# Expert-weight prefetches and one weight split moved to other places in a one-core hybrid decoder kernel

## The chip, the cores and the metric

The kernel runs on one core of a Trainium2 chip. The metric is the device time of one execution in microseconds. Every engine (TensorE or PE, VectorE or DVE, ScalarE or ACT, GpSimd or POOL, and SyncE or SP, which issues most of the DMAs) runs its own instruction list in order, and they wait for one another by semaphores.

## What the reference computes

544 tokens (a prompt of 512 and 8 samples of 4) of width 1024 go through one layer: a mixer with three gated branches, then a mixture of 32 experts, then a last norm. Cut to what matters here:

```python
h = rms_norm(x) @ w_in                      # pool | u | v | conv a | conv gate | 3 * 1024 gates
ya, yb, yc = pool_branch(...), sgu_branch(...), conv_branch(...)
merged = ga * (ya @ wb_pool) + gb * (yb @ wb_sgu) + gc * (yc @ wb_conv)
x = x + merged @ w_out
grp = argmax(softmax(xn @ w_group)); expert = top 2 of the 8 in that group
y[token] += gate * ((silu(xb @ w_gate_e[e]) * (xb @ w_up_e[e])) @ w_down_e[e])
out = rms_norm(x + y)
```

## The kernel before

All products of the mixer are made from a high and a low part of each operand. For a tile of weights, SP loads it (`load(n)`), ScalarE rounds it into its high part (`cast(n)`, L869), VectorE subtracts to get the low part (`low(n)`, L1081), and PE multiplies: three matmuls of 272 columns for each of 8 (gate tiles) or 4 (branch tiles) steps and both halves of the tokens. The tiles pass through a ring of four slots; `load(n)` waits until the product that used the slot is made (semaphore `product`, or `half_rows`), so a gate or branch tile is loaded about four tiles ahead. A gate tile has 512 KB, a branch tile 256 KB. The four tiles of the output product, called out (i, s), have 1 MB each and take two slots each.

The last mixer stage is a loop over the branches b = 0, 1, 2 and the eight column tiles j: gate (b, j), then branch (b, j). ScalarE makes the sigmoid of the gate (`take_gate`), VectorE multiplies and adds to `merged` (`merge`). For b = 2 the merged tile is split too: `high_merged` on ScalarE (L962), `low_merged` on VectorE (L1253). The output product's first token chunk waits tile by tile for `merged_low` (L687). After it x is added, the routing is worked out (logits, softmax, top 2, places of the tokens, mostly on VectorE), and ScalarE writes the normalised rows `xn2`, which SP stores to DRAM (`xn2_rows`) and POOL gathers from there for each expert (L1534).

The expert weights are 96 pieces of 2 MB, three to an expert (gate, up, down). They go into ten slots of SBUF, called `room`, which cover the memory that the mixer used, so each piece can be loaded only when what lay there is dead. Ten are loaded ahead: piece 0 early, 1 and 2 during b = 2, 3 and 4 during the output product, 5 to 9 after it. Piece 10 and all later ones wait until an earlier expert has given back its slot (`gu_done`, `dn_done`). The order of SP's list is written out by hand, and everything that stands behind a wait of SP is issued after it.

Of the kernel before, what the change touches and what calls it, by code (L numbers as in the profile page):

```python
# [13 lines left out]
P = 128  # L14
# [3 lines left out]
KW = W // P  # L18
SEQ = 512
NSEQ, STEP = 8, 4  # L20
NS = NSEQ * STEP
# [79 lines left out]
NJ = D // P  # L101
# [34 lines left out]
def program(nc, d, out, ctx):  # L136
# [170 lines left out]
    product = sem("product")  # L307
# [116 lines left out]
    def made(name):  # L424
        return used[name] + 1
# [87 lines left out]
    @block.sync  # L513
    def _(sp):
        def load(n):
            for done, count in before_load(n):
                sp.wait_ge(done, count)
            sp.dma_start(raw_of(n), loads[n]).then_inc(raw_loaded[ring_of[n][0]], 16)

        def load_piece(i):  # L520
            e, m = i // 3, piece_kind(i)
            dst = pieces[piece_slot(i)].rearrange("p (h c) -> p h c", h=2)
            sp.dma_start(dst, expert_dn(e) if m == 2 else expert_gu(m, e)).then_inc(piece_loaded[piece_slot(i)], 16)

        sp.dma_start(cst[:, 0:P], d["shape_constants"][:, 0:P]).then_inc(ident_loaded, 16)
        for c in range(NCH):
            src = d["x_prompt"][0][c * P:(c + 1) * P] if c < NCH - 1 else d["x_sample"].rearrange("b i n -> (b i) n")
            sp.dma_start(x[0:chunk_rows(c), c], src).then_inc(x_loaded[c], 16)
            if c == 0:
                sp.dma_start(mix_row[:], d["mix_norm_g"][0].partition_broadcast(P)).then_inc(mix_loaded, 16)  # L530
        for n in range(NSLOT):
            load(n)
        sp.dma_start(param_rows[0:124, 0], d["conv_w"][0].rearrange("k (q c) -> (k q) c", c=P)).then_inc(param_loaded, 16)
        for first, name in ((MG, "mix_norm_g"), (PSC, "pool_scale"), (CB, "conv_b"), (CG, "conv_norm_g"),
                            (CNB, "conv_norm_b"), (24, "ffn_norm_g")):
            rows = d[name][0].rearrange("(k c) -> k c", c=P)
            sp.dma_start(param_rows[first:first + rows.shape[0], 1], rows).then_inc(param_loaded, 16)
        for a in range(2):
            sp.dma_start(conv_rows[0:120, a], d["state_conv"][0][4 * a:4 * a + 4].rearrange("b i c -> (b i) c")).then_inc(rows_loaded, 16)
        sp.dma_start(pool_rows[0:120], d["state_pool"][0].rearrange("b i c -> (b i) c")).then_inc(rows_loaded, 16)  # L540
        sp.dma_start(sgu_w_rows[:], d["sgu_w"][0].rearrange("h t s -> t h s")).then_inc(rows_loaded, 16)
        sp.dma_start(cst[:, P:], d["shape_constants"][:, P:]).then_inc(const_loaded, 16)
        for n in range(NSLOT, N_LOADS):
            load(n)
            if n == NSLOT:
                load_piece(0)
            if n == load_of[("branch", 2, 1)]:
                sp.wait_ge(product, made(("branch", 1, NJ - 1)))
                sp.wait_ge(conv_done, 1)
                load_piece(1)  # L550
            if n == load_of[("branch", 2, 2)]:
                load_piece(2)
            if n == load_of[("branch", 2, 4)]:
                sp.wait_ge(yc_done, KW)
                sp.dma_start(x[:, 0:4], d["x_prompt"][0].rearrange("(c p) n -> p c n", p=P)).then_inc(x_again, 16)
                sp.dma_start(x[0:NS, 4], d["x_sample"].rearrange("b i n -> (b i) n")).then_inc(x_again, 16)
            if n in (load_of[("out", 0, 1)], load_of[("out", 1, 0)]):
                sp.wait_ge(product, made(("gate", 2, NJ - 1)))
                load_piece(3 if n == load_of[("out", 0, 1)] else 4)
        for c in range(NCH):  # L560
            sp.wait_ge(xn2_done, c + 1)
            n = chunk_rows(c)
            sp.dma_start(xn2_dram[c * P:c * P + n], xn2[0:n, c]).then_inc(xn2_stored, 16)
        for i in (5, 6, 9):
            load_piece(i)
        sp.wait_ge(xn2_stored, 16 * NCH)
        for i in (7, 8):
            load_piece(i)
        sp.wait_ge(routed, 1)
        sp.dma_start(final_row[:], d["final_norm_g"].partition_broadcast(P)).then_inc(final_loaded, 16)  # L570
        for i in range(NPIECE, 3 * NE):
            e, m = divmod(i - NPIECE, 3)
            sp.wait_ge(dn_done if m == 2 else gu_done, e + 1)
            load_piece(i)

        n_over = sp.value_load(ovf[0:1, NOVF:NOVF + 1], min_val=0, max_val=NOVF)
        with sp.Fori(0, NOVF) as j:
            with sp.If(n_over > j):
                e = sp.value_load(ovf[0:1, bass.ds(j, 1)], min_val=0, max_val=NE - 1)
                sp.wait_ge(dn_done, NE + j)  # L580
                for m in range(3):
                    dst = pieces[m].rearrange("p (h c) -> p h c", h=2)
                    sp.dma_start(dst, expert_dn(e) if m == 2 else expert_gu(m, e)).then_inc(over_loaded, 16)

        sp.wait_ge(dn_done, n_over + NE)
        sp.wait_ge(scattered[0], n_over * 16 + 16 * (NE // 2))
        sp.wait_ge(scattered[1], 16 * (NE // 2))
        y_rows = y_dram.rearrange("(t f) n -> t (f n)", f=4)
        for c in (4, 0, 1, 2, 3):
            n = chunk_rows(c)  # L590
            sp.dma_start(y_back[c][0:n], y_rows[c * P:c * P + n]).then_inc(y_loaded[c], 16)
        for i, c in enumerate(FINAL_ORDER):
            sp.wait_ge(final_done, i + 1)
            n = chunk_rows(c)
            dst = out["y_prompt"][0][c * P:(c + 1) * P] if c < NCH - 1 else out["y_sample"].rearrange("b i n -> (b i) n")
            sp.dma_start(dst, x[0:n, c]).then_inc(outs_stored, 16)
        sp.wait_ge(outs_stored, 16 * NCH)
        sp.wait_ge(chunk_stored, 16)
        sp.wait_ge(states_stored, 16 * (4 + 2 * NSEQ))
# [261 lines left out]
    def _(act):  # L861
# [100 lines left out]
        def high_merged(j):  # L962
            act.wait_ge(merged_done, j + 1)
            nc.scalar.copy(m_high[:, j], merged[:, j]).then_inc(merged_high, 1)

        for b in range(3):
            for j in range(NJ):
                n = load_of[("gate", b, j)]
                cast(n + 2)
                take_gate(b, j)  # L970
                if b == 2 and j > 0:
                    high_merged(j - 1)
                if (b, j) == (2, NJ - 1):
                    high_merged(j)
                cast(n + 3)
                if (b, j) == (0, 1):
                    act.wait_ge(sgu_done, KW + 1)
                    for h in range(KW):
                        nc.scalar.copy(y_high[1][:, h], yb[:, h]).then_inc(sgu_high, 1)
                if (b, j) == (1, SUM_AT[0]):  # L980
                    act.wait_ge(states_stored, 16 * (4 + 2 * NSEQ))
                    act.wait_ge(chunk_stored, 16)
                    for q in range(KW):
                        act.wait_ge(centred, q + 1)
                        nc.scalar.activation(squares[:, q], yc[:, q], ACT.Square).then_inc(squared, 1)
                if (b, j) == (1, SUM_AT[1]):
                    act.wait_ge(dve_took, emptied(("sum", 1)))
                    nc.scalar.activation(row_a[:], row_a[:], ACT.Sqrt).then_inc(root, 1)
                if (b, j) == (1, SUM_AT[1] + 1):
                    for q in range(KW):  # L990
                        act.wait_ge(swish_in, q + 1)
                        if q >= 2:
                            act.wait_ge(yc_done, q - 1)
                        nc.scalar.activation(swish[:, q % 2], yc[:, q], ACT.Sigmoid).then_inc(swish_sig, 1)
                if (b, j) == (1, SUM_AT[1] + 2):
                    for q in range(KW):
                        act.wait_ge(yc_done, q + 1)
                        nc.scalar.copy(y_high[2][:, q], yc[:, q]).then_inc(conv_high, 1)
# [73 lines left out]
    def _(dve):  # L1072
# [185 lines left out]
        for b in range(3):  # L1258
            for j in range(NJ):
# [26 lines left out]
                if (b, j) == (1, SUM_AT[1] + 1):  # L1286
                    dve.wait_ge(root, NCH + 2)
                    own(v.reciprocal(row_a[:], row_a[:]))
                    for q in range(KW):
                        own(v.tensor_tensor(yc[:, q], yc[:, q], row_a[:], ALU.mult))  # L1290
                        v.tensor_scalar(yc[:, q], yc[:, q], param[:, CG + q:CG + q + 1], param[:, CNB + q:CNB + q + 1],
                                        ALU.mult, ALU.add).then_inc(swish_in, 1)
                if (b, j) != (2, NJ - 1):
                    low(n + 3)
                if b == 0:
                    taps(min(FIRST + EACH * j + EACH - 4, KW * TAPS), min(FIRST + EACH * j + EACH, KW * TAPS))
                merge(b, j)
# [8 lines left out]
                if b == 2 and j > 0:  # L1306
                    low_merged(j - 1)
        low_merged(NJ - 1)
        low(load_of[("out", 0, 1)])
        for s in range(2):  # L1310
            low(load_of[("out", 0, s)] + 2)

# [292 lines left out]
```

## Time and profile before

| | |
|---|---|
| three runs | 1017.38, 1017.86, 1019.73 us, median 1017.86 |
| the profiled execution | 1017.86 us, span 1016.0 us |
| PE busy | 845.6 us, 83% |
| DVE busy | 363.1 us, 36% |
| ACT busy | 202.9 us, 20% |
| POOL busy | 108.5 us, 11% |
| DMA | 262.70 MB, mean 259 GB/s |

The busy times are shares of the span and overlap. The mixer runs to about 437 us, the second half of the output product and the routing to about 497, the experts from about 507 to 980, and the last sum and norm to the end. The time of an execution is a little longer than its span, which begins with the first instruction and ends with the last.

### The profile page before, as it was taken

Reading aid. Unit: us, or ns where it says so; the run is one execution under the profiler, and the core shown is the slowest. Engines: PE = TensorE matmul, PEld = TensorE weight load, DVE = VectorE, ACT = ScalarE, POOL = GpSimd, SP = SyncE. Lnnn points to the kernel's source line nnn. Section 1 sums busy time; section 2 is a strip of 40 time slices with the busy share of each in tenths; the row PEclk is TensorE's granted clock in tenths of the full one; section 3 lists DMA queues with packets and bytes.
Section 4 is the critical chain, followed back from the end, with each engine's and each line's share of the span. In section 5 each row is a group of like instructions: output and inputs, shape, how many; then the busy total and the mean of one; then the engine's idle time right before and its main releaser. Section 6 shows DMA issues by size and latency. Waiting matters only on the chain.

```text
span 1016.0 us, 12987 instructions
## 1 busy us (share of the span) xinstructions
PE 845.6 (83%) x5199; PEld 596.0 (59%) x5199; DVE 363.1 (36%) x561; ACT 202.9 (20%) x344; POOL 108.5 (11%) x170
## 2 busy tenths in 40 slices
PE   3999999999899999976188988888877778777750
PEld 2999999999899999974133333333333333333310
DVE  4365769999829444025400000000000000000008
ACT  6322233322135332025010011011000000000003
POOL 3000003000000000000111111111101101011004
PEclk9999999999999999998599999999999999999995
DMA  8532222223224654402969999999999999999934
GB/s 267 189 97 65 83 81 66 84 76 92 63 63 136 235 160 169 168 1 105 419 264 419 419 420 420 419 419 419 419 420 418 421 420 420 419 420 420 411 140 197
DMA packets 97738, 262.70 MB, mean 259 GB/s; under 512 B 6795, under 2 KB 67015, under 8 KB 72549
## 3 DMA queue, kind: packets, MB, share of 16 engines
q1 hardware_dynamic: 91397, 250.87, 63.4%
q0 software_dynamic: 6288, 11.05, 3.0%
q8 instruction: 42, 0.69, 0.3%
q14 instruction: 11, 0.09, 0.0%
HBM read 256.61 MB, written 13.74 MB: 266 GB/s over the span
## 4 chain that ended last, share of the span: by engine, by line
PE 72%; DVE 15%; issue 7%; DMA 4%; ACT 2%; DVEq 0%; SPq 0%; POOLq 0%; POOL 0%; ACTq 0%
PE ps L814 23%; PE ps L623 22%; PE ps L834 13%; PE ps L690 8%; DVE yc L1133 5%; PE ps L805 2%; DVE w_low L1084 2%; PE ps L825 2%; DVE hid L1443 1%; DMA x<-in_x_prompt 1%; DMA pair_raw<-in_w_out 1%; DVE x L1468 1%; PE ps L734 1%; DMA xg<-xn_rows,idx_now 1%; DVE x L1469 1%
## 5 line engine op out<-in xcount | busy, mean ns | idle before, releaser
L814 PE MATMUL ps<-room,xgT 128*64 128x512 f32 x1024 | 233.6, 609 | 27.6 <-issue 26.7
L814 PEld LDWEIGHTS ps<-room,xgT 128*64 128x64 f32 x1024 | 87.9, 140 | 170.1 <-issue 170.1
L1436 DVE TENSOR_TENSOR xgT<-ps,norm_g 128x512 f32<-128x512 f32 x32 | 22.1, 692 | 432.3 <-PE ps L805 432.3
L623 PE MATMUL ps<-x_high,w_high 128*128 128x272 f32 x640 | 174.9, 291 | 2.0 <-DVE x_low L1090 2.0
L623 PE MATMUL ps<-x_low,w_high 128*128 128x272 f32 x640 | 173.7, 289 | 0.0
L834 PE MATMUL ps<-room,hT 128*64 128x512 f32 x512 | 127.1, 640 | 16.4 <-issue 15.3
L623 PE MATMUL ps<-x_high,w_low 128*128 128x272 f32 x640 | 133.5, 290 | 0.0
L623 PEld LDWEIGHTS ps<-x_high,w_high 128*128 128x128 f32 x640 | 121.6, 190 | 2.4 <-DVE x_low L1090 2.1
L623 PEld LDWEIGHTS ps<-x_low,w_high 128*128 128x128 f32 x640 | 121.2, 189 | 0.1
L623 PEld LDWEIGHTS ps<-x_high,w_low 128*128 128x128 f32 x640 | 100.8, 189 | 0.0
L1084 DVE TENSOR_TENSOR w_low<-w_raw,w_high 128x1024 fp32r<-128x1024 f32 x64 | 65.1, 1023 | 71.3 <-ACT w_high L872 71.2
L834 PEld LDWEIGHTS ps<-room,hT 128*64 128x64 f32 x512 | 43.4, 145 | 78.0 <-issue 78.0
L1133 DVE SCALAR_TENSOR_TENSOR yc<-cext,param,yc 128x512 f32<-128x512 f32 x120 | 81.8, 751 | 0.0
L1546 POOL DMA_INDIRECT expert_rows<-yo,idx_now x32 | 32.7, 1022 | 375.3 <-ACT yo L1048 364.9
L872 ACT CAST w_high<-w_raw 128x1024 fp32r<-128x1024 f32 x64 | 56.7, 888 | 71.6 <-DMA w_raw<-in_w_in 71.6
L1036 ACT ACTIVATE silu<-ps 128x256 f32<-128x256 f32 x32 | 12.3, 384 | 229.9 <-PE ps L814 229.9
L623 PE MATMUL ps<-y_high,w_high 128*128 128x272 f32 x192 | 52.7, 292 | 4.1 <-DVE w_low L1084 4.1
L623 PE MATMUL ps<-y_low,w_high 128*128 128x272 f32 x192 | 52.6, 292 | 0.0
L690 PE MATMUL ps<-pair_high,m_high 128*128 128x256 f32 (+1 forms) x160 | 45.8, 286 | 5.6 <-DVE x L1319 5.1
L825 PE MATMUL ps<-cst,hid 128*128 128x128 f32 x64 | 16.1, 334 | 35.9 <-DVE hid L1443 35.9
L690 PE MATMUL ps<-pair_low,m_high 128*128 128x256 f32 (+1 forms) x160 | 45.6, 285 | 0.0
L690 PE MATMUL ps<-pair_high,m_low 128*128 128x256 f32 (+1 forms) x160 | 45.3, 283 | 0.0
(255 smaller groups left out, 901.0 us busy)
## 6 DMA issues: line engine op xcount, KB each, us to landing
room<-in_w_up_e SPq DMA_DIRECT2D x32, 2048.0 KB, 33.9
room<-in_w_gate_e SPq DMA_DIRECT2D x32, 2048.0 KB, 34.1
room<-in_w_down_e SPq DMA_DIRECT2D x32, 2048.0 KB, 34.0
w_raw<-in_w_in SPq DMA_DIRECT2D x40, 512.0 KB, 3.9
pair_raw<-in_w_out SPq DMA_DIRECT2D x4, 1024.0 KB, 5.1
y_back<-expert_rows SPq DMA_DIRECT2D x4, 1024.0 KB, 8.4
x<-in_x_prompt SPq DMA_DIRECT2D x4, 512.0 KB, 10.5
pair_raw<-in_w_in SPq DMA_DIRECT2D x2, 1024.0 KB, 5.0
```

Of the source, the lines that this page charges most:

```text
L623: last = pe.matmul(ps[:, 2 * r + half, 0:HT], w[:, k], part[:, k, half * HT:(half + 1) * HT], start=(k == 0 and len(parts) == 2 and part i ...
L690: last = pe.matmul(ps[0:n, b, s * 256:(s + 1) * 256], part[:, k, c * P:c * P + n], w[:, k], start=(k == 0 and part is high and w is wh), s ...
L805: last = pe.transpose(ps[:, s, c * P:(c + 1) * P], v[:, :, c], ident)
L814: last = pe.matmul(ps[g * CAP:(g + 1) * CAP, 2 + s].rearrange("p (m f) -> p m f", m=2), xgT[s][:, k % 4, (k // 4) * CAP:(k // 4 + 1) * CAP ...
L825: last = pe.transpose(ps[:, 4 + s, c * P:(c + 1) * P], v[:, :, c], ident)
L834: last = pe.matmul(ps[g * CAP:(g + 1) * CAP, 6 + s], hT[s][:, k % 2, (k // 2) * CAP:(k // 2 + 1) * CAP], w[:, k, g * W:(g + 1) * W], start ...
L872: nc.scalar.copy(high_of(n), raw_of(n)).then_inc(high_ready, 1)
L1036: nc.scalar.activation(silu_of[s], ps[:, 2 + s, 0:256], ACT.Silu).then_inc(sig_ready, 1)
L1084: v.tensor_tensor(low_of(n), raw_of(n), high_of(n).bitcast(F32), ALU.subtract).then_inc(low_ready, 1)
L1133: v.scalar_tensor_tensor(acc, src, w, acc, ALU.mult, ALU.add).then_inc(tap_step, 1)
L1436: v.tensor_tensor(xgT[s].rearrange("p c (h m) -> p c h m", h=2), ps[:, s].rearrange("p (c h m) -> p c h m", c=4, h=2), wide(norm_g8[:].rea ...
L1546: pool.indirect_dma_start(y_dram, bass.IndirectOffsetOnAxis(ap=idx_now[:, 2 + s:3 + s], axis=0), yo[s], None, bounds_check=4 * T - 1, oob_ ...
```

## The change

Five edits, the first four in SP's list, the last in those of ScalarE and VectorE:

- Pieces 1 and 2 are issued together ahead of the load of gate (2,0), behind a wait for `conv_done` and for the product of branch (1,7). Before they were issued after branch (2,1) and branch (2,2).
- x is loaded again ahead of gate (2,3); before, it was after branch (2,4).
- Pieces 3 and 4 are issued together after out (0,1); before, 4 was after out (1,0).
- Pieces 5, 6 and 9 are issued when the logits' product is made (`product` at N_T + 1), ahead of the five stores of `xn2`; before, they followed the stores.
- In the last step, (b, j) = (2, 7), ScalarE rounds out (0,1) ahead of `high_merged(7)`, and VectorE makes its low part ahead of `merge(2, 7)`; before, both came after all of `merged` was split.

```diff
--- before.py
+++ after.py
@@ -541,28 +541,29 @@
         sp.dma_start(sgu_w_rows[:], d["sgu_w"][0].rearrange("h t s -> t h s")).then_inc(rows_loaded, 16)
         sp.dma_start(cst[:, P:], d["shape_constants"][:, P:]).then_inc(const_loaded, 16)
         for n in range(NSLOT, N_LOADS):
+            if n == load_of[("gate", 2, 0)]:
+                sp.wait_ge(conv_done, 1)
+                sp.wait_ge(product, made(("branch", 1, NJ - 1)))
+                for i in range(1, 3):
+                    load_piece(i)
+            if n == load_of[("gate", 2, 3)]:
+                sp.wait_ge(yc_done, KW)
+                sp.dma_start(x[:, 0:4], d["x_prompt"][0].rearrange("(c p) n -> p c n", p=P)).then_inc(x_again, 16)
+                sp.dma_start(x[0:NS, 4], d["x_sample"].rearrange("b i n -> (b i) n")).then_inc(x_again, 16)
             load(n)
             if n == NSLOT:
                 load_piece(0)
-            if n == load_of[("branch", 2, 1)]:
-                sp.wait_ge(product, made(("branch", 1, NJ - 1)))
-                sp.wait_ge(conv_done, 1)
-                load_piece(1)
-            if n == load_of[("branch", 2, 2)]:
-                load_piece(2)
-            if n == load_of[("branch", 2, 4)]:
-                sp.wait_ge(yc_done, KW)
-                sp.dma_start(x[:, 0:4], d["x_prompt"][0].rearrange("(c p) n -> p c n", p=P)).then_inc(x_again, 16)
-                sp.dma_start(x[0:NS, 4], d["x_sample"].rearrange("b i n -> (b i) n")).then_inc(x_again, 16)
-            if n in (load_of[("out", 0, 1)], load_of[("out", 1, 0)]):
+            if n == load_of[("out", 0, 1)]:
                 sp.wait_ge(product, made(("gate", 2, NJ - 1)))
-                load_piece(3 if n == load_of[("out", 0, 1)] else 4)
+                for i in range(3, 5):
+                    load_piece(i)
+        sp.wait_ge(product, N_T + 1)
+        for i in (5, 6, 9):
+            load_piece(i)
         for c in range(NCH):
             sp.wait_ge(xn2_done, c + 1)
             n = chunk_rows(c)
             sp.dma_start(xn2_dram[c * P:c * P + n], xn2[0:n, c]).then_inc(xn2_stored, 16)
-        for i in (5, 6, 9):
-            load_piece(i)
         sp.wait_ge(xn2_stored, 16 * NCH)
         for i in (7, 8):
             load_piece(i)
@@ -970,9 +971,9 @@
                 take_gate(b, j)
                 if b == 2 and j > 0:
                     high_merged(j - 1)
+                cast(n + 3)
                 if (b, j) == (2, NJ - 1):
                     high_merged(j)
-                cast(n + 3)
                 if (b, j) == (0, 1):
                     act.wait_ge(sgu_done, KW + 1)
                     for h in range(KW):
@@ -1290,8 +1291,7 @@
                         own(v.tensor_tensor(yc[:, q], yc[:, q], row_a[:], ALU.mult))
                         v.tensor_scalar(yc[:, q], yc[:, q], param[:, CG + q:CG + q + 1], param[:, CNB + q:CNB + q + 1],
                                         ALU.mult, ALU.add).then_inc(swish_in, 1)
-                if (b, j) != (2, NJ - 1):
-                    low(n + 3)
+                low(n + 3)
                 if b == 0:
                     taps(min(FIRST + EACH * j + EACH - 4, KW * TAPS), min(FIRST + EACH * j + EACH, KW * TAPS))
                 merge(b, j)
@@ -1306,7 +1306,6 @@
                 if b == 2 and j > 0:
                     low_merged(j - 1)
         low_merged(NJ - 1)
-        low(load_of[("out", 0, 1)])
         for s in range(2):
             low(load_of[("out", 0, s)] + 2)
```

SP's list around the first edit, kernel before (w_raw0 to w_raw3 are the ring slots, w_raw0 with in_w_in at the top is gate (2,0), room is a piece):

```order
L518 DMA w_raw0_65<-in_w_in 128x8x128
L518 DMA w_raw1_66<-in_w_branch_conv 128x4x128
L518 DMA w_raw2_67<-in_w_in 128x8x128
L518 DMA w_raw3_68<-in_w_branch_conv 128x4x128
L523 DMA room_120<-in_w_gate_e 128x2x2048
L518 DMA w_raw0_65<-in_w_in 128x8x128
L518 DMA w_raw1_66<-in_w_branch_conv 128x4x128
L523 DMA room_120<-in_w_down_e 128x2x2048
```

And in the changed kernel, from the same place:

```order
L523 DMA room_120<-in_w_gate_e 128x2x2048
L523 DMA room_120<-in_w_down_e 128x2x2048
L518 DMA w_raw0_65<-in_w_in 128x8x128
L518 DMA w_raw1_66<-in_w_branch_conv 128x4x128
L518 DMA w_raw2_67<-in_w_in 128x8x128
L518 DMA w_raw3_68<-in_w_branch_conv 128x4x128
L518 DMA w_raw0_65<-in_w_in 128x8x128
L518 DMA w_raw1_66<-in_w_branch_conv 128x4x128
```

The two pieces have moved ahead of the four weight tiles gate (2,0) to branch (2,1).

VectorE's list in the steps (2,6) and (2,7), kernel before (pair_low0 is out (0,0), pair_low1 out (0,1), the first m_low is merged 5, the last two are merged 6 and 7):

```order
L1255 TENSOR_TENSOR m_low_89<-merged_88,m_high_90 128x544
L1084 TENSOR_TENSOR pair_low0_77<-pair_raw0_75,pair_high0_73 128x2048
L1247 TENSOR_TENSOR tmp_94<-ps,gates_92 128x544
L1251 TENSOR_TENSOR merged_88<-merged_88,tmp_94 128x544
L1255 TENSOR_TENSOR m_low_89<-merged_88,m_high_90 128x544 x2
L1084 TENSOR_TENSOR pair_low1_78<-pair_raw1_76,pair_high1_74 128x2048
```

And in the changed kernel:

```order
L1256 TENSOR_TENSOR m_low_89<-merged_88,m_high_90 128x544
L1085 TENSOR_TENSOR pair_low0_77<-pair_raw0_75,pair_high0_73 128x2048
L1085 TENSOR_TENSOR pair_low1_78<-pair_raw1_76,pair_high1_74 128x2048
L1248 TENSOR_TENSOR tmp_94<-ps,gates_92 128x544
L1252 TENSOR_TENSOR merged_88<-merged_88,tmp_94 128x544
L1256 TENSOR_TENSOR m_low_89<-merged_88,m_high_90 128x544 x2
```

The low part of out (0,1) has moved ahead of the merge of tile 7 and of the last two splits of merged.

SP's list after the output product, kernel before (xn2_rows are the stores, final_row comes once the routing is done):

```order
L563 DMA xn2_rows<-xn2_134 128x1024 x4
L563 DMA xn2_rows<-xn2_134 32x1024
L523 DMA room_120<-in_w_down_e 128x2x2048
L523 DMA room_120<-in_w_up_e 128x2x2048
L523 DMA room_120<-in_w_gate_e 128x2x2048 x2
L523 DMA room_120<-in_w_down_e 128x2x2048
L570 DMA final_row_133<-in_final_norm_g 128x1024
```

And in the changed kernel:

```order
L523 DMA room_120<-in_w_down_e 128x2x2048
L523 DMA room_120<-in_w_up_e 128x2x2048
L523 DMA room_120<-in_w_gate_e 128x2x2048
L566 DMA xn2_rows<-xn2_134 128x1024 x4
L566 DMA xn2_rows<-xn2_134 32x1024
L523 DMA room_120<-in_w_gate_e 128x2x2048
L523 DMA room_120<-in_w_down_e 128x2x2048
L571 DMA final_row_133<-in_final_norm_g 128x1024
```

Three of the five pieces now stand ahead of the five stores.

## Rows read from the trace of the kernel before

**Rows 1.** Head of the page.

```profile
span 1016.0 us, 12987 instructions
```

**Rows 2.** Table of windows; after each engine's time come clock, DMA share, GB/s.

```profile
core 0: us, PE busy (x) PEld busy (x) DVE busy (x) ACT busy (x) POOL busy (x), PEclk, DMA share, GB/s
300.00:388.00 88.00, 88.00 (x701) 87.86 (x701) 47.00 (x59) 31.78 (x46) 0.00 (x0) 1.00 0.48 155
433.00:474.00 41.00, 35.54 (x269) 29.55 (x269) 12.72 (x21) 13.05 (x30) 0.00 (x0) 0.96 0.00 1
708.00:980.00 272.00, 216.47 (x928) 85.18 (x930) 17.62 (x35) 23.20 (x52) 39.41 (x64) 0.96 0.97 402
```

**Rows 3.** Timeline of SP's queue, 312 to 331 us: start, duration, instruction.

```profile
312.69 0.37 SPq L518 DMA_DIRECT2D w_raw<-in_w_in  x1
...
324.74 0.37 SPq L518 DMA_DIRECT2D w_raw<-in_w_branch_conv  x1
325.59 0.37 SPq L523 DMA_DIRECT2D room<-in_w_gate_e  x1
330.94 0.37 SPq L518 DMA_DIRECT2D w_raw<-in_w_in  x1
```

**Rows 4.** DMA issued at 325.59: KB, us from issue to landing.

```profile
room<-in_w_gate_e SPq DMA_DIRECT2D x1, 2048.0 KB, 9.3
```

**Rows 5.** DMA issued at 330.94, same columns.

```profile
w_raw<-in_w_in SPq DMA_DIRECT2D x1, 512.0 KB, 5.4
```

**Rows 6.** Timeline of SP's queue, 470 to 520 us.

```profile
474.52 4.47 SPq L563 DMA_DIRECT2D xn_rows<-xn  x5
479.04 0.97 SPq L523 DMA_DIRECT2D room<-in_w_down_e  x1
480.05 0.51 SPq L523 DMA_DIRECT2D room<-in_w_up_e  x1
...
497.04 0.35 SPq L570 DMA_DIRECT2D final_row<-in_final_norm_g  x1
516.66 0.37 SPq L523 DMA_DIRECT2D room<-in_w_up_e  x1
```

**Rows 7.** DMAs issued at 479.04 and 480.05, to landing.

```profile
room<-in_w_down_e SPq DMA_DIRECT2D x1, 2048.0 KB, 8.7
room<-in_w_up_e SPq DMA_DIRECT2D x1, 2048.0 KB, 12.6
```

**Rows 8.** Timelines of ScalarE and VectorE, the weights of gate (2,2).

```profile
336.33 1.05 ACT L872 CAST w_high<-w_raw 128x1024 fp32r<-128x1024 f32 x1 [4.25 <-DMA w_raw<-in_w_in]
...
337.41 1.23 DVE L1084 TENSOR_TENSOR w_low<-w_raw,w_high 128x1024 fp32r<-128x1024 f32 x1 [1.97 <-ACT w_high L872]
```

**Rows 9.** Table of windows, one stretch around PE's second wait.

```profile
432.00:443.00 11.00, 5.91 (x38) 5.70 (x38) 5.27 (x6) 5.36 (x11) 0.00 (x0) 0.84 0.00 1
```

**Rows 10.** Chain that ended last, 498 to 531 us.

```profile
498.25 6.78 DMA xg<-xn_rows,idx_now
...
507.13 9.52 PE ps L814 x32
...
523.61 6.87 PE ps L814 x32
```

**Rows 11.** Timeline of VectorE, 395 to 407 us.

```profile
395.27 2.29 DVE L1084 TENSOR_TENSOR pair_low<-pair_raw,pair_high 128x2048 fp32r<-128x2048 f32 x1 [4.94 <-ACT pair_high L872]
397.48 0.72 DVE L1247 TENSOR_TENSOR tmp<-ps,gates 128x544 f32<-128x544 f32 x1
...
398.87 1.52 DVE L1255 TENSOR_TENSOR m_low<-merged,m_high 128x544 fp32r<-128x544 f32 x2
404.31 2.29 DVE L1084 TENSOR_TENSOR pair_low<-pair_raw,pair_high 128x2048 fp32r<-128x2048 f32 x1 [3.92 <-ACT pair_high L872]
```

**Rows 12.** Timeline of VectorE, the logits' last product taken.

```profile
473.00 0.42 DVE L1335 COPY logit_rows<-ps 36x256 f32<-36x256 f32 x1 [0.28 <-PE ps L758]
```

**Rows 13.** The last scatter, alone in the queues, issue to landing.

```profile
expert_rows<-yo,idx_now POOLq DMA_INDIRECT x1, 2.4
```

## The prediction, made before the changed kernel was run

> **What bounds the kernel now.** I read the page's head first, for the span, then the table of windows, to see stage by stage whether the matrix engine (PE) or the DMA engines are full. The span is 1016.0 us [rows 1]. In the gate and branch tiles PE is busy for 88.00 of 88.00 us at full clock while the DMA engines are half empty, so a weight tile that comes late there is paid in full. From 433 to 474 us DMA moves almost nothing (1 GB/s). From 708 to 980 us DMA is 97% busy at 402 GB/s and PE 80%: the last two thirds of the experts run at the pace of their weights [rows 2].
>
> Then the SP queue's own timeline, because the change is mostly about its order. Each gate weight tile is issued when the tile two places back is made, 12 us ahead of its use: gate (2,0) at 312.69, while PE gets to it only at 324.7, when branch (1,7) is made and SP issues branch (2,1). Piece 1 follows at 325.59, with gate (2,2) behind it at 330.94 [rows 3]. Piece 1 takes 9.3 us to land, so it lands at 334.9 [rows 4]; gate (2,2) takes 5.4 us and lands at 336.3, 1.4 us behind it [rows 5]. That is a queue served in order. At 474.52 SP stores the normalised rows, at 479.04 to 482 it issues the last five of the ten pieces, at 497.04 the routing is done, and the eleventh piece goes out at 516.66, when expert 0 has given back its first slots [rows 6]. Of the last five pieces the first takes 8.7 us and the second 12.6 us, that is, they land at 487.7 and 492.65: one piece per 4.9 us when the queue is deep [rows 7]. Five such pieces are in by about 507.4. So all ten slots are full some 9 us before the first is given back, and the weight stream that sets the end starts from expert 0, not from the prefetch. Bringing prefetches forward gains nothing at the end; whatever delays expert 0 is passed on whole.
>
> **Part A: pieces 1 and 2 ahead of gate (2,0).** SP now waits for branch (1,7) before it issues them, and four weight tiles are queued behind that wait. Nothing is left in front of PE: it makes branch (1,7) at 324.7 and then has no weights. Working:
> - SP's two waits before the first piece: before, it went out 0.85 us after the issue at 324.74, of which 0.37 was that issue. I take 0.4 [rows 3].
> - first piece: 8.7 [rows 7] to 9.3 [rows 4]; I take 9.0, the middle.
> - second piece behind it: 4.9 [rows 7].
> - gate (2,0), 512 KB, behind that: 1.45, the step seen at gate (2,2) [rows 4, 5].
> - ScalarE's rounding: the DVE step starts 1.08 after it; DVE's low part 1.23; hand-over to PE about 0.05: 2.35 [rows 8].
>
> Sum 0.4 + 9.0 + 4.9 + 1.45 + 2.35 = 18.1 us of idle PE. Bounds: 17.8 and 18.4 from the first piece; if the second piece and the tile moved at once beside the first, 0.4 + 9.3 + 2.35 = 12. Behind the wait, ScalarE holds the gate (1,7) sigmoid behind its rounding of gate (2,0), and DVE the merge of (1,7) and the low parts of branch C's input; with the tile landed at 340.5 these end at about 346.5, while PE, which starts gate (2,0) at about 342.8 and needs 6.2 us for it (324.74 to 330.94 in [rows 3]), wants them at 349: hidden.
>
> The Trainium skill's page "DMA: Bandwidth & Descriptors" (Anatomy of one DMA) fits a DMA as about 2.0 us plus its bytes at 436 GB/s. By that fit a piece of 2.10 MB alone would land in 6.8 us, where the trace has 9.3 [rows 4], and the 4.72 MB up to gate (2,0) in 12.8 us in place of 15.35; the whole would then come out at about 1044. I go by the trace.
>
> The reload of x moves from ahead of gate (2,5) to ahead of gate (2,3). It has the same place relative to the loads around it, and PE is full across its old place [rows 2]: I take nothing, with 2 us above it if a tile then comes late.
>
> **The clock.** Between 432 and 443 PE stands for 5.1 of 11.00 us, and the granted clock over that window is 0.84: 3.5 us at half speed, 1.8 lost at most [rows 9]. After the long wait for routing, the first expert's 32 matmuls take 9.52 us where the next take 6.87: 2.65 more [rows 10]. The new stall of A is longer than the first and shorter than the second; I take 2.0, between 1.0 and 2.65.
>
> **Part B: out (0,1) ahead of the last merge.** Before, DVE makes the low part of out (0,0) at 395.27, merges tile 7 at 397.48 and makes the last two low parts of merged from 398.87; only then, at 404.31, comes the low part of out (0,1), which had waited 3.92 us more for its weights, whose load can't be issued before branch (2,7) is made, at about 397.4 [rows 11]. Now that operation stands ahead of the merge. The load goes out no sooner, since its ring slots are those of gate and branch (2,7). So DVE waits until 404.31, works 2.21 (the step from 395.27 to 397.48), and starts the merge at 406.5 in place of 397.48: 9.0 us later. ScalarE's rounding of merged 7 follows the merge in both kernels. PE needs merged 7 in the first token chunk of out (0,0), so it stands for those 9.0 us, and the early low part of out (0,1) gives nothing back, since PE wants it only after the 120 matmuls of out (0,0). Another 2.0 for the clock (1.0 to 2.65), B = 11.0. The lower bound of B is 6: if half of the wait for the load were gone; no row suggests it. Piece 4 now follows piece 3 at once. Out (1,0) is loaded when out (0,0) is made, which B itself moves 9 us back, more than the 4.9 of a piece: nothing.
>
> **Part C: pieces 5, 6, 9 ahead of the stores.** They now go out when the logits are made, at about 472.9 (DVE takes these at 473.00) [rows 12]. In the same queue the stores, issued from 474.5, wait behind them: 472.9 + 8.7 + 2 x 4.9 = 491.4, then 2.2 MB of stores at the rate of a piece (4.9 for 2.1 MB), 5.2: stored at 496.6, against routing done at 497.04 [rows 6]. So POOL's first gather starts as before or up to 1 us later. But pieces 7 and 8 are now issued only at about 497, and the queue is empty for some 2 us in which the gather can run. It took 6.78 us beside a full queue [rows 10]; a transfer of the same shape (a scatter) alone takes 2.4 [rows 13]. The gain lies between 0 and 4.4, less up to 1, and the stores may be later by 2: I take 2.5 gained, nearer the empty queue; bounds 4.4 gained to 2 lost.
>
> **Sum.** 18.1 + 2.0 + 9.0 + 2.0 - 2.5 = 28.6 us. The profiled execution took 1017.86 us as a whole, 1.9 more than its span, and is itself the median of the runs shown. 1017.9 + 28.6 = 1046.5. All the low ends together (A 17.8 + 1.0, B 9.0 + 1.0, C -4.4) give 1042.3, the high ones (18.4 + 2.65 + 2, 9.0 + 2.65, + 2) 1054.6.
>
> **Rivals.**
> 1. The weight tiles overtake the pieces, so gate (2,0) comes soon: 3.6 to 5.9 us after issue. A is then 0.4 + 1.5 of issues + 5 + 2.35, about 9, with 1.5 for the clock; total 1017.9 + 10.5 + 11 - 2.5 = 1037. The same page (Queues, rings and completion order) says that completion is not first in, first out for DMAs from one engine. For it: such a rule; against: gate (2,2) landed after piece 1 [rows 4, 5]. 7%.
> 2. Only one of the stalls is real, B's being hidden because the load of out (0,1) is in by the time DVE comes to it: 1017.9 + 20.1 - 2.5 = 1035.5. Against it: DVE did wait for it, 3.92 us even after the merge [rows 11]. 5%.
> 3. The stores land late behind the pieces, being writes, and the gather waits: 6 us more than C's value, 1052.5. 10%; it lies inside the range.
> 4. Faster: the idle stretch of the DMA engines from 433 to 474 [rows 2] is put to use, and the experts' tail from 708 on, which waits on weights, ends up to 41 us sooner: 1046.5 - 41 = 1005.5. It decides the sign as soon as more than 28.6 us of stream come forward. Against: three pieces are 14.7 us, and the ten slots are full before expert 0 gives one back in either order [rows 6, 7]. 3%.
> 5. The reordered waits are met when they are reached and the change does nothing: 1017.9. Against: branch (1,7) can't be made 12 us early. 1%.
>
> **Chances.** The forecast with both stalls, 74%. The range is 1038 to 1053.5: it holds the forecast's own range but its last 1 us and rival 3, and nearly reaches rival 1. A measurement of this kernel tells some 0.2% (2 us) from no change: faster 0.03, same 0.01, slower 0.96.
>
> **What would show it.** Right: PE idle for about 18 us after branch (1,7), ended by DVE's low part of gate (2,0) waiting on a DMA; half clock after it; a second PE gap of about 9 us in the first chunk of out (0,0), with DVE waiting for the out (0,1) load ahead of its merge; the row stores landing around 496.6 plus the shift of A and B; the first gather faster than 6.78 us; unchanged length from expert 0's first matmul to the end. Wrong: gate (2,0) landing before the pieces, a second gap that is missing, or a shorter expert stage.

## The result, and the profile after

The changed kernel takes 1048.44 us (median of four runs, 1047.65 to 1050.16) against 1017.62 us for the kernel before (1016.93 to 1019.73): a ratio of 1.0303, with a 95% interval of 1.0286 to 1.0319. That is 30.8 us slower where 28.6 were forecast, 1048.4 against 1046.5. The profiled execution took 1050.63 us with a span of 1048.8, so it lies 2.2 us above the median; the sums below are of its span, which grew by 32.8 from [rows 1].

The head of the page of the changed kernel: the span, then PE's busy time, its busy tenths and its granted clock in 40 slices of 26.2 us.

```profile
span 1048.8 us, 12987 instructions
...
PE 849.6 (81%) x5199; PEld 599.9 (57%) x5199; DVE 362.7 (35%) x561; ACT 202.9 (19%) x344; POOL 108.5 (10%) x170
...
PE   3999999998993999679258888888887877787750
...
PEclk9999999999997899889669999999999999999985
```

In PE's busy tenths the 3 in the thirteenth slice and the 6 in the seventeenth are new. PE's busy time is 4 us more and its instructions are the same, so it ran some of them slower; the rest of the 32.8 us is PE standing still. The waits of PE between 320 and 475 us name both dips (us in total, times, longest):

```profile
PE ps L624 <- DVE w_low L1085: 17.3, 1, 17.3
PE ps L691 <- DVE m_low L1256: 8.7, 1, 8.7
PE ps L691 <- DVE x L1318: 5.2, 1, 5.2
```

The first is for the low part of gate (2,0), the second for the last low parts of merged, and the third was in the kernel before too. The chain that ended last (start, duration, what) gives the steps, to be held against [rows 3], [rows 11] and [rows 10]:

```profile
324.13 0.37 SPq L523
...
325.06 13.90 DMA w_raw<-in_w_in
338.98 1.05 ACT w_high L873
340.06 1.24 DVE w_low L1085
...
341.33 75.52 PE ps L624 x576
...
426.13 0.73 DVE tmp L1248
426.88 0.73 DVE merged L1252
427.61 0.64 DVE m_low L1256
...
428.30 28.39 PE ps L691 x222
...
510.22 19.00 DMA xn_rows<-xn
...
530.51 6.96 DMA xg<-xn_rows,idx_now
...
539.59 9.87 PE ps L815 x32
...
556.42 6.87 PE ps L815 x32
```

SP's queue in the same trace:

```profile
324.54 0.47 SPq L523 DMA_DIRECT2D room<-in_w_down_e  x1
...
325.94 7.78 SPq L518 DMA_DIRECT2D w_raw<-in_w_branch_conv  x1
...
350.28 0.37 SPq L518 DMA_DIRECT2D w_raw<-in_w_in  x1
...
504.46 0.37 SPq L523 DMA_DIRECT2D room<-in_w_down_e  x1
...
506.06 4.69 SPq L566 DMA_DIRECT2D xn_rows<-xn  x5
529.24 0.38 SPq L523 DMA_DIRECT2D room<-in_w_gate_e  x1
...
549.47 0.37 SPq L523 DMA_DIRECT2D room<-in_w_up_e  x1
```

Three things are to be seen. SP issues the first piece at 324.13, gate (2,0) only at 325.06, and that tile lands 13.90 us later; PE goes on at 341.33. Tile 7 is merged at 426.13. And the row stores, issued from 506.06, are the chain's item from 510.22 on, 19.00 us long: SP issues pieces 7 and 8 after it, at 529.24, and POOL's first gather goes out at 530.51 and takes 6.96 us, no less than the 6.78 of [rows 10].

From the first release of a slot (549.47 here, 516.66 in [rows 6]) to the end of the span it is 499.3 us in both kernels (1048.8 - 549.47, 1016.0 - 516.66). The expert stage has neither gained nor lost anything.

### The profile page after: what moved, and what is told of

It is laid out like the page before. It is cut to its first block, busy times and chain, and to the rows that moved or that the text cites. A ratio compares the mean times of both kernels' runs of the same rounds, so it can differ in the third digit from the quotient of the medians.

```text
span 1048.8 us, 12987 instructions
## 1 busy us (share of the span) xinstructions
PE 849.6 (81%) x5199; PEld 599.9 (57%) x5199; DVE 362.7 (35%) x561; ACT 202.9 (19%) x344; POOL 108.5 (10%) x170
## 4 chain that ended last, share of the span: by engine, by line
PE 71%; DVE 13%; issue 7%; DMA 7%; ACT 2%; DVEq 0%; SPq 0%; POOLq 0%; POOL 0%; ACTq 0%
PE ps L624 22%; PE ps L815 22%; PE ps L835 12%; PE ps L691 8%; DVE yc L1134 5%; PE ps L806 2%; DMA xn_rows<-xn 2%; DVE w_low L1085 2%; PE ps L826 2%; DMA w_raw<-in_w_in 1%; DVE hid L1442 1%; DMA x<-in_x_prompt 1%; DMA pair_raw<-in_w_out 1%; DVE x L1467 1%; PE ps L735 1%
## 5 line engine op out<-in xcount | busy, mean ns | idle before, releaser
L624 PE MATMUL ps<-x_high,w_high 128*128 128x272 f32 x640 | 176.3, 293 | 19.2 <-DVE w_low L1085 17.3
## 6 DMA issues: line engine op xcount, KB each, us to landing
x<-in_x_prompt SPq DMA_DIRECT2D x4, 512.0 KB, 10.4
```

The source lines that it names most:

```text
L624: last = pe.matmul(ps[:, 2 * r + half, 0:HT], w[:, k], part[:, k, half * HT:(half + 1) * HT], start=(k == 0 and len(parts) == 2 and part i ...
```

## The experiments

All are timed beside the kernel before on the same chip. Its medians there were 1018.84, 1018.51 and 1019.13 us, so ratios are compared rather than times.

**Part A alone.** The kernel before, with

```diff
+            if n == load_of[("gate", 2, 0)]:
+                sp.wait_ge(conv_done, 1)
+                sp.wait_ge(product, made(("branch", 1, NJ - 1)))
+                for i in range(1, 3):
+                    load_piece(i)
             load(n)
...
-            if n == load_of[("branch", 2, 1)]:
-                sp.wait_ge(product, made(("branch", 1, NJ - 1)))
-                sp.wait_ge(conv_done, 1)
-                load_piece(1)
-            if n == load_of[("branch", 2, 2)]:
-                load_piece(2)
```

> The kernel before with part A alone: pieces 1 and 2 and the wait for branch (1,7) stand ahead of gate (2,0); x, pieces 3 to 9 and the split order as before. Theory (stall of PE until two pieces and a tile have come through one queue, then half clock): PE idle 17 to 18 us after branch (1,7), gate (2,0) takes 9 us in place of 6, nothing gives it back: 1017.6 + 20 = 1037.5, between 1036 and 1040. Rival (the two stalls of the changed kernel share a cost, such as the clock, so that A alone is worth much less or more than a stall's 20): below 1035 or above 1041.

Measured: 1039.07 us, ratio 1.0204 (1.0187 to 1.0221), 20 to 21 us. The time lies in the expected range. Its profile shows one long PE wait, for the low part of gate (2,0):

```profile
PE ps L622 <- DVE w_low L1083: 17.4, 1, 17.4
```

**Part B alone.**

```diff
+                cast(n + 3)
                 if (b, j) == (2, NJ - 1):
                     high_merged(j)
-                cast(n + 3)
...
-                if (b, j) != (2, NJ - 1):
-                    low(n + 3)
+                low(n + 3)
...
-        low(load_of[("out", 0, 1)])
```

> The kernel before with part B alone: out (0,1) is rounded and split ahead of the last merge. Theory: the merge of tile 7 starts 9.0 us later, PE stands for 8 to 9 us in the first chunk of out (0,0) and then runs 3 to 4 us at half clock: 1017.6 + 10.5 = 1028, between 1026.5 and 1030. Rival (the wait is partly hidden when the low part of out (0,1) is already made for the second pass): PE's gap is there but returned, total under 1024.

Measured: 1029.28 us, ratio 1.0102 (1.0085 to 1.0119), 10.4 us, in the expected range. PE waits for the last low parts of merged, and nothing of it comes back:

```profile
PE ps L690 <- DVE m_low L1255: 8.5, 1, 8.5
```

**Part C alone.**

```diff
+        sp.wait_ge(product, N_T + 1)
+        for i in (5, 6, 9):
+            load_piece(i)
         for c in range(NCH):
             sp.wait_ge(xn2_done, c + 1)
...
-        for i in (5, 6, 9):
-            load_piece(i)
```

> The kernel before with part C alone: pieces 5, 6 and 9 ahead of the row stores. Theory now (the stores land about 1 us after routing is done and the first gather takes 7 us beside pieces 7 and 8 as it did before): 1017.6 + 1 = 1018.5, first gather 6.9 us. Rival 1 (the sum of the prediction: the gather meets an empty queue and takes 2.4 to 4.5 us): 1015.1, between 1013 and 1016.5. Rival 2 (the stores are held up much longer): over 1022.

Measured: 1018.84 us, ratio 0.9999 (0.9990 to 1.0009). SP issues piece 7 before POOL issues the first gather, and the gather takes 6.88 us:

```profile
498.45 0.38 SPq L523 DMA_DIRECT2D room<-in_w_gate_e  x1
...
499.75 6.88 DMA xg<-xn_rows,idx_now
```

Rival 1, which was the term of the prediction, is out, and so is rival 2. The three excesses, 0.0204 + 0.0102 - 0.0001, add up to 0.0305 against the whole change's 0.0303. The intervals of the three together leave 2 to 3 us open; within that the parts add up, and the moves of x and of piece 4, which none of the three has, cost nothing in it.

**The wait of part A without the pieces.**

```diff
+            if n == load_of[("gate", 2, 0)]:
+                sp.wait_ge(conv_done, 1)
+                sp.wait_ge(product, made(("branch", 1, NJ - 1)))
             load(n)
```

> The kernel before with the wait of part A alone: SP waits for branch (1,7) ahead of gate (2,0), but pieces 1 and 2 stay where they were. Theory (of A's 17 us, 3.9 + 2.4 + 0.4 are the wait and the tile's own way in, the rest is the pieces in the queue): PE idle 6.7 us, about 1.5 for the clock: 1017.6 + 8.2 = 1025.8, between 1023.5 and 1028. Rival (the wait itself is the cost, and the pieces run beside the tiles): as e1, about 1037.

Measured: 1027.07 us, ratio 1.0076 (1.0055 to 1.0096), 7.7 us, in the expected range:

```profile
PE ps L626 <- DVE w_low L1087: 6.4, 1, 6.4
```

So of part A's 17.4 us of waiting some 6.4 are the wait for branch (1,7) with the tile's own way in, and 11.0 are the two pieces that stand in the queue ahead of the tile.

**The clock in part A.** PE is given work in the stall, whose product is written over:

```diff
+                if (b, j) == (2, 0):
+                    r = begin(("gate", 2, 0))
+                    for _ in range(132):
+                        pe.matmul(ps[:, 2 * r, 0:HT], x_high[:, 0, 0:P], x_high[:, 1, 0:HT], start=True, stop=True)
                 column_tile(("gate", b, j), xs, KD)
```

> The kernel before with part A alone, and PE runs 132 matmuls of 272 columns on old data in the stall ahead of gate (2,0); their product is written over. They take about 16.5 us, less than the stall of 17.3. Theory (the granted clock falls because PE stands still, and gate (2,0) takes 9 us in place of 6 for it): the clock stays at 1.00, gate (2,0) takes 6.2 us, 2.5 to 2.9 us less than with part A alone: 1039.1 - 2.8 = 1036.3, between 1035 and 1037.5. Rival (gate (2,0) is slow for another reason, such as the weight tiles arriving beside it): still 9 us and 1039.

Measured: 1035.54 us, ratio 1.0160 (1.0143 to 1.0177) against part A's 1.0204. The windows of the two kernels (busy times of PE, its weight loads, VectorE, ScalarE, GpSimd, then granted clock, DMA share, GB/s), first part A alone, then with the filler:

```profile
341.00:346.00 5.00, 4.41 (x19) 4.41 (x20) 4.97 (x9) 3.44 (x6) 0.00 (x0) 0.50 0.08 20
346.00:351.00 5.00, 5.00 (x38) 5.00 (x37) 1.20 (x2) 0.61 (x2) 0.00 (x0) 0.89 0.01 3
```

```profile
324.00:341.00 17.00, 17.00 (x136) 17.00 (x136) 0.00 (x0) 0.00 (x0) 0.00 (x0) 1.00 0.89 313
341.00:346.00 5.00, 3.70 (x30) 3.48 (x29) 3.87 (x6) 4.99 (x8) 0.00 (x0) 1.00 0.39 95
346.00:351.00 5.00, 5.00 (x42) 5.00 (x41) 3.12 (x5) 1.37 (x3) 0.00 (x0) 1.00 0.04 10
```

With PE busy the clock stays at 1.00; without, PE runs at 0.50, which is 1.2 of 2.4 GHz, until after 346. Gate (2,0) takes 8.8 us in one (341.59 to 350.38) and 6.3 in the other (343.38 to 349.70): 2.5 us are the clock. The time lies in the expected range, but fell by 3.5 to 4.5 us, more than the tile explains. From the end of branch (1,7) on, the two profiled executions differ by 3.5 us. Up to the end of gate (2,0) 1.9 have come (there the tile was ready 0.6 us later than without the filler). Another 0.5 come at the start of out (0,0), 0.8 at the third wait (4.7 us, then 25.28 for the 192 matmuls after it, in place of 5.2 and 25.54), and 0.4 after that. What makes the last 1.6 us is not shown.

**Pieces 7 and 8 held until the first gather has landed**, in the changed kernel and in the one before:

```diff
         sp.wait_ge(xn2_stored, 16 * NCH)
+        sp.wait_ge(xg_loaded[0], 16)
         for i in (7, 8):
             load_piece(i)
```

> The changed kernel, with pieces 7 and 8 held until the first gather has landed. Theory (the first gather takes 7 us because the two pieces of the same moment fill the DMA engines): the gather takes 2.4 to 3 us, everything after it comes 4.2 us sooner, 1048.4 - 4.2 = 1044.2, between 1043 and 1045.5. Rival (the gather's 7 us are its own: POOL's descriptors and the writes it follows): gather still over 6 us and 1048. A second rival: the pieces held are missed by expert 2 or the stream, 1048 with a short gather.

> The kernel before, with pieces 7 and 8 held until the first gather has landed. Theory as above: gather 2.4 to 3.5 us in place of 6.8, 1017.6 - 4 = 1013.6, between 1012.3 and 1015. Rival (own cost of the gather): 1017.6.

Measured: in the changed kernel 1046.84 us, ratio 1.0280 (1.0263 to 1.0297), 2.3 us less than without; in the kernel before 1016.18 us, ratio 0.9975 (0.9963 to 0.9986). The chain of the changed kernel with held pieces:

```profile
510.83 18.50 DMA xn_rows<-xn
...
530.63 2.92 DMA xg<-xn_rows,idx_now
...
535.66 9.61 PE ps L816 x32
```

The gather takes 2.92 us where it took 6.96: its length is contention with the two pieces, as the theory had it. But in both kernels only about 2.4 of the 4 us reached the end, and both times lie outside the ranges expected. The windows of the kernel before with held pieces show why:

```profile
505.00:510.00 5.00, 5.00 (x20) 1.74 (x18) 0.00 (x0) 0.00 (x0) 0.59 (x2) 0.73 1.01 422
510.00:515.00 5.00, 3.60 (x18) 1.33 (x14) 0.98 (x2) 1.67 (x2) 0.00 (x0) 1.00 1.00 416
```

Its first slot is released at 512.95, and the DMA engines are still full at 1.00 with the held pieces, while the kernel before has them at rest from 510 to 515:

```profile
510.00:515.00 5.00, 5.00 (x20) 1.64 (x18) 0.00 (x0) 0.00 (x0) 0.00 (x0) 0.80 0.00 1
```

The stream of later pieces therefore starts late, and the stretch from first release to the end is 500.75 us in place of 499.3.

**Pieces 5 and 6 issued when the output product is made.** Their slots lie under the weight ring and m_high alone, so they need not wait for the logits:

```diff
+        sp.wait_ge(product, N_O)
+        for i in (5, 6):
+            load_piece(i)
         for c in range(NCH):
             sp.wait_ge(xn2_done, c + 1)
...
-        for i in (5, 6, 9):
-            load_piece(i)
+        load_piece(9)
```

> The kernel before, with pieces 5 and 6 issued when the output product is made (their slots hold nothing else then), ahead of the row stores by 13 us; 9, 7 and 8 after the stores as before, nothing held. Theory (the first gather's 4 us are contention, and holding pieces gave 1.4 to 2 of them back because the queue was then still full when expert 0 released its first slots): all ten pieces are in at about 498.5, the gather takes 2.5 to 4 us, DMA is idle again before the first release: 1018.5 - 4 = 1014.5, between 1013 and 1016. Rival (early pieces bring nothing whatever their place, as in part C): 1018.5.

Measured: 1015.18 us, ratio 0.9962 (0.9948 to 0.9976), 3.9 us gained, in the expected range. The gather takes 3.1 us, and after it the DMA engines are at rest before the first release at 513.16:

```profile
505.00:510.00 5.00, 5.00 (x20) 1.62 (x18) 0.00 (x0) 0.00 (x0) 0.92 (x2) 0.72 0.12 32
510.00:513.00 3.00, 3.00 (x16) 0.87 (x12) 0.00 (x0) 0.00 (x0) 0.00 (x0) 1.00 0.00 0
```

From there to the end it is 499.2 us. So early pieces do bring something, if they go out early enough to be through before the stores and the gather; part C's, issued 12 us later, only changed places with the stores.

**x added before the low part of out (1,1).** On VectorE the additions that free the PSUM slots of out (0, .) stood behind a low part that waits for weights:

```diff
-        for s in range(2):
-            low(load_of[("out", 0, s)] + 2)
+        low(load_of[("out", 0, 0)] + 2)
         dve.wait_ge(x_again, 32)
         for i in range(2):
+            if i == 1:
+                low(load_of[("out", 0, 1)] + 2)
             for c in range(NCH):
```

> As the kernel before with pieces 7 and 8 held, and VectorE adds x to the first half of the output product ahead of its low part of out (1,1), not behind it. Theory: PE's wait of 5.1 us near 432 to 437 goes, with up to 1.4 us of half clock after it: 1013.6 - 6 = 1007.6, between 1006 and 1009.5. Rival (out (1,1) itself is then late for PE, since its load, rounding and low part take 9.5 us from out (0,1)): less than 3 us gained, 1011.

Measured, with held pieces: 1007.66 us, ratio 0.9897 (0.9880 to 0.9913), 8.5 us less than with held pieces alone. PE's third wait, 5.1 us, is gone. The kernel beats its expected gain of 6; half clock after that wait costs more than [rows 9] let one think, which gives 2.9 us of it: 192 matmuls take 25.51 us with held pieces alone, and at this kernel's pace (457 in 53.90 us) they would take 22.6.

> The same, with x added to the first half of the output product ahead of the low part of out (1,1). Theory: both gains in full, 1018.5 - 4 - 8.5 = 1006, between 1004.5 and 1007.5. Rival: the earlier end of the output product puts pieces 5 and 6 beside nothing new, but piece 9, 7, 8 beside the gather: as the kernel with held pieces, 1007.7.

Measured, with pieces 5 and 6 early in place of the hold: 1007.30 us, ratio 0.9882 (0.9865 to 0.9898). By its ratio that is 12.0 us below the kernel before, the lowest time here, but it cannot be told from 1007.66. The time alone therefore doesn't settle the rival; the gather does, at 3.3 us, since beside full pieces it took 6.5 to 7.0.

**The changed kernel with part A undone.**

```diff
-            if n == load_of[("gate", 2, 0)]:
-                sp.wait_ge(conv_done, 1)
-                sp.wait_ge(product, made(("branch", 1, NJ - 1)))
-                for i in range(1, 3):
-                    load_piece(i)
...
+            if n == load_of[("branch", 2, 1)]:
+                sp.wait_ge(product, made(("branch", 1, NJ - 1)))
+                sp.wait_ge(conv_done, 1)
+                load_piece(1)
+            if n == load_of[("branch", 2, 2)]:
+                load_piece(2)
```

> The changed kernel with part A undone: pieces 1 and 2 again after branch (2,1) and (2,2), x still ahead of gate (2,3), B and C as changed. Theory (parts add up: B 10.5, C 1, the move of x nothing): 1048.4 - 20 = 1028.6, between 1027 and 1031. Rival (the earlier reload of x, now next to piece 2, delays gate (2,3) or a neighbour): PE idle in b = 2, over 1032.

Measured: 1032.53 us, ratio 1.0138 (1.0121 to 1.0155), where B and C alone give 1.0102 - 0.0001: about 3.8 us more. The rival held. Piece 2 and x, 4.3 MB, now stand together ahead of gate (2,3), which lands 11.9 us after its issue; this is the row of that DMA:

```profile
w_raw<-in_w_in SPq DMA_DIRECT2D x1, 512.0 KB, 11.9
```

PE waits 2.3 us for it, and the tile itself then takes 7.9 us (352.94 to 360.80) in place of 6.0, at a granted clock of 0.79. In the changed kernel piece 2 is long through by then, and PE has no such wait. So the move of x is free beside part A, and costs some 4 us without it.

## Why the prediction came out as it did, point by point

**What bounds the kernel** held. The stage from 300 us on passes every late weight tile on in full, and the expert stage is tied to the first release (499.3 us after it in both kernels). "Bringing prefetches forward gains nothing at the end" held for the stream of pieces, but was too general: pieces 5 and 6 issued 12 us sooner than in part C gained 3.9 us, by leaving the gather alone.

**Part A** was forecast at 18.1 us of idle PE, and 17.3 were measured. The first piece went out right at PE's last product (0.4 taken, next to nothing measured). First piece 8.0 us to land, where I took 9.0 from 8.7 and 9.3; the second at 337.1 (issue at 324.54, 12.6 us), 5.0 behind it, against 4.9; gate (2,0) at 338.96, 1.8 behind that, against 1.45; rounding and low part 2.37 against 2.35. The first piece, outside the bounds I gave it, made the difference. Both rows it was taken from are of a piece that did not go out into an empty queue: a tile of 256 KB was issued 0.85 us before the one of [rows 4], and the row stores just before the one of [rows 7]. In the wait-only kernel the tile landed 4.0 us after its issue, so by the terms of the sum the two pieces add 9.0 + 4.9 + 1.45 - 4.0 = 11.35 us to the stall; they added 11.0. The Trainium skill's fit ("DMA: Bandwidth & Descriptors", Anatomy of one DMA), which it gives for DMAs issued by GpSimd and not for SP's, has 12.8 us for the queue up to gate (2,0). The trace has 14.8 from the first issue, nearer to the sum from rows with its 15.35.

**The clock after A** was forecast at 2.0, and gate (2,0) took 8.95 us (341.33 to 350.28) in place of 6.2: 2.75. The filler shows 2.5 of such a stretch to be the clock.

**Part B** was forecast at 9.0 + 2.0. The merge of tile 7 came 28.65 us later than before (426.13 against 397.48), of which 19.6 were there already (SP's load of out (0,0): 407.79 against 388.19), so 9.05 for B. With the clock it was 10.5 at the end of out (0,1), and 10.4 in the kernel with B alone.

**Part C is the step that failed.** I took 2.5 us gained, because "the queue is empty for some 2 us in which the gather can run". The landing of the stores was off by 1.1 us, inside its bounds: 529.2, 0.7 after the routing tables at 528.56, against a forecast of 0.4 before them. But the gather found no empty queue. SP issued pieces 7 and 8 at 529.24, 1.3 us before POOL issued the gather at 530.51, since both wait for the same stores and POOL has index work to do first. The windows of the changed kernel:

```profile
529.00:531.00 2.00, 0.00 (x0) 0.00 (x0) 0.00 (x0) 0.00 (x0) 0.67 (x2) 0.50 0.34 49
531.00:533.00 2.00, 0.00 (x0) 0.00 (x0) 0.00 (x0) 0.00 (x0) 1.11 (x3) 0.50 0.88 332
533.00:535.00 2.00, 0.00 (x0) 0.00 (x0) 0.00 (x0) 0.00 (x0) 0.75 (x1) 0.50 1.01 428
```

By the time data moved at all, the queue of the pieces moved with it. Measured, C was 0.9 us lost in this execution (gather landed at 537.47 against 505.03, 32.44, with 31.54 there at the logits' last product, 504.54 against [rows 12]), and nothing in the kernel with C alone. The 2.4 us of [rows 13] was near the price of a gather alone (2.92 with held pieces), but was applied to a place where it isn't alone.

**A term I had not put down**: the old third wait of PE, unchanged at 5.2 us, cost more afterwards, 25.46 us for the 192 matmuls behind it where the kernel before took 24.23. Of the eleven profiled kernels that have this wait, nine took 25.10 to 25.57 us for them. The two others are the kernel before and, with 24.14, the changed kernel with held pieces, whose output product is the same as in the changed kernel. So the kernel before was profiled with a short one, and the 1.2 us are a difference between executions and not the change's.

The terms by the profile: -0.65 (a difference that was there before 324 us) + 17.2 and 2.75 for A and its clock, and 0.3 gathered over the rest of the branch, make 19.6; + 10.5 for B; + 1.4 for the third wait; + 0.9 for C; + 0.35 for the first expert's matmuls, 9.87 us at the lower clock against 9.52: 32.8 with rounding. Held against the forecast, the stall of A was 0.9 too high and B 0.5; the clock was some 2.5 too low, with the third wait; the early 0.65 and the gathered 0.3 take off 0.35; and C's 3.4 us make up most of the 4.2 that this execution lies above 28.6.

By the medians the account is shorter: part A 20.8 us for 20.1 forecast, part B 10.4 for 11.0, part C nothing for a gain of 2.5. The 2.2 us that the forecast was short are thus C's. That A came out so near is in part luck, as its stall was sized too long and its clock too short.

**The rivals.** That weight tiles overtake the pieces is refuted by the 13.9 us; that B is hidden, by the 8.7 us wait; that early pieces bring the end forward, by the 499.3 us. Late stores (rival 3) cost under 1 us, not 6. That the change does nothing is refuted by the ratio of 1.0303.

## What to carry to other kernels

In a list of DMAs written by hand, a wait must stand behind every load that somebody needs sooner than what the wait is for. Here the first of four small tiles had been issued 12 us early, and holding them back cost 20 us, by the wait and even more by the two large transfers that it let through first. An early prefetch pays only if a slot or a transfer that comes later is really short of time: look for the first release of a slot, and ask whether all of them were full by then. When a transfer's time alone is used to price a gain, ask who else is released by the same event, and whether they issue first.

## What the runs showed of the hardware that was not expected

- With two pieces of 2 MB and a tile outstanding, SP's issue of the next tile took 7.78 us in place of 0.37 (325.94 in the queue above), and 8.05 in the kernel with part A alone. It held that tile and the two behind it back, which cost nothing here, since none of the three was wanted before 350 us.
- A first 2 MB piece with nothing of SP's ahead of it landed in 7.7 us (pieces 5 and 6 early), 7.9 (part C alone), 8.0 (here), 8.1 (part A alone) and 8.7 us (the filler), and with something issued just ahead in 8.7 and 9.3 [rows 7, 4]. The second landed 4.9 to 5.0 us behind the first. So a first piece is uncertain by about 1 us, and a row is worth most where the same things stand ahead of it.
- A gather of 128 rows of 2 KB took 2.9 us alone (3.1 and 3.3 in the two kernels with pieces 5 and 6 early) and 6.5 to 7.0 beside a full queue of another engine, whether the last of the other transfers was issued 1 us or 16 us before it.
- Half clock after the same wait of 5 us cost between 1.5 and 2.9 us from one execution to another (24.14 to 25.57 us for the same 192 matmuls, 22.6 at full speed).
